# Weaving the first two projection tiles of a hybrid decoder layer and dividing their preparation anew among the engines

**Profile.** The page is one execution under the profiler, slowest core; times in us unless marked ns, Lnnn a source line. Parts: engine busy times, 40 slices in busy tenths (PEclk is TensorE's granted clock), DMA queues, the critical chain, the costliest instruction groups (busy, mean ns, idle before and its releaser), DMA issues.

```text
span 1076.5 us, 17801 instructions; the slowest of 8 cores (1067.7 to 1076.5 us)
## 1 busy us (share of the span) xinstructions
PE 894.2 (83%) x7566; PEld 468.7 (44%) x7566; DVE 427.6 (40%) x772; ACT 250.6 (23%) x473; POOL 98.9 (9%) x50
## 2 busy tenths in 40 slices
PE   3899798999999999999998897667766776766775
PEld 1585556867676766667555432111111111111112
DVE  7840268876777777686854411000000000000003
ACT  6312233243433334343432301000000000000010
POOL 6301111011111111111000000000000000000000
PEclk9899899999999999998998999999999999999998
DMA  9377662154443435352699999999999999999993
GB/s 284 104 211 247 220 193 89 61 145 138 126 132 113 137 118 165 118 165 79 190 331 334 330 333 329 336 319 349 325 338 327 326 342 326 342 331 328 341 329 133
DMA packets 72382, 255.31 MB, mean 237 GB/s; under 512 B 8304, under 2 KB 9584, under 8 KB 72304
## 3 DMA queue, kind: packets, MB, share of 16 engines
q1 hardware_dynamic: 72304, 254.19, 73.1%
HBM read 253.63 MB, written 0.52 MB: 236 GB/s over the span
## 4 chain that ended last, share of the span: by engine, by line
PE 45%; DMA 39%; DVE 11%; DVEq 2%; issue 1%; ACT 1%; POOL 0%; SPq 0%
DMA raw<-w_slots 39%; PE bank L1271 10%; PE bank L1286 6%; PE bank L1288 5%; PE bank L1287 5%; PE bank L1281 3%; DVE kbuf L893 1%; DVE H L1026 1%; DVE middle L964 1%; PE bank L1306 1%; PE bank L1592 1%; PE bank L1455 1%; PE bank L1620 1%; DVEq L857 1%; PE bank L1468 1%
## 5 line engine op out<-in xcount | busy, mean ns | idle before, releaser
L1271 PE MATMUL bank<-raw,H 128*64 128x512 f32 x704 | 189.0, 616 | 80.7 <-DMA raw<-w_slots 78.1
L1286 PE MATMUL bank<-H,whi 128*128 128x512 f32 x272 | 121.6, 447 | 25.2 <-DVE H L1026 12.3
L1271 PEld LDWEIGHTS bank<-raw,H 128*64 128x64 f32 x704 | 35.8, 135 | 223.3 <-DMA raw<-w_slots 187.4
L1264 PE MATMUL bank<-raw,G 128*64 128x512 f32 x352 | 94.8, 616 | 41.8 <-DMA raw<-w_slots 41.3
L617 POOL TENSOR_TENSOR wlo<-raw,whi 128x1024 fp32r<-128x1024 f32 x32 | 77.7, 2430 | 387.0 <-ACT whi L624 387.0
L1287 PE MATMUL bank<-H,whi 128*128 128x512 f32 x272 | 110.5, 406 | 0.0
L1288 PE MATMUL bank<-H,wlo 128*128 128x512 f32 x272 | 110.2, 405 | 0.0
L624 ACT ACTIVATE token_major<-bank 128x512 f32<-128x512 f32 x38 | 22.7, 597 | 371.0 <-PE bank L1271 370.9
L938 DVE TENSOR_TENSOR gate_n<-bank,rstd 128x256 f32<-128x256 f32 x11 | 4.7, 424 | 231.2 <-PE bank L1306 231.1
L1286 PEld LDWEIGHTS bank<-H,whi 128*128 128x128 f32 x272 | 53.1, 195 | 53.4 <-issue 20.2
L1271 PE MATMUL bank<-raw,H_own 128*64 128x512 f32 x320 | 75.7, 598 | 0.7 <-DMA raw<-w_slots 0.6
(11 more groups left out here) (244 smaller groups left out, 1159.2 us busy)
## 6 DMA issues: line engine op xcount, KB each, us to landing
raw<-w_slots SPq DMA_DIRECT2D x470, 512.0 KB, 18.6
X<-xT SPq DMA_DIRECT2D x8, 512.0 KB, 11.3
ups<-w_ups SPq DMA_DIRECT2D x8, 192.0 KB, 7.5
cst<-consts SPq DMA_DIRECT2D x1, 512.0 KB, 12.6
resid<-x_own SPq DMA_DIRECT2D x1, 512.0 KB, 19.8
out<-final SPq DMA_DIRECT2D x2, 256.0 KB, 2.2
mask_stage<-mask_f SPq DMA_DIRECT2D x1, 224.0 KB, 5.2
att_const<-att_cst SPq DMA_DIRECT2D x1, 104.0 KB, 6.0
```

What stands on the lines that cost most here:

```text
L1264: return PE.matmul(down_acc[c][heads[e], :], G2[t.index % 2][:, k, :], columns, start=t.index == 0 and k < 2, stop=t.index == NF - 1 and k ...
L1271: return PE.matmul(dense[BANK[s.tile]][heads[k_at % 2], :], tokens, columns, start=k_at < 2, stop=k_at >= t.slots * WM_K - 2)
L1286: PE.matmul(bank[:], hi, H[:, s.k, 0, :], start=s.tile_start, stop=False)
```

**Starting point.**

| what | before |
|---|---|
| median of the timed runs, us | 1089.55 |
| the profiled execution's own time, us | 1079.17 |
| its span on the slowest core, us | 1076.5 |
| PE / DVE / ACT / POOL busy, share of the span | 83% / 40% / 23% / 9% |
| chain that ended last: PE / DMA / DVE | 45% / 39% / 11% |
| ACT `whi<-raw`, 128x1024, mean of one | 1054 ns |
| DVE `wlo<-raw,whi`, 128x1024, at the start, mean of one | 1675 ns |
| decay's product on PE (L1356), in the chain | starts at 65.07 us |
| the narrow products behind it (L1281, x192), in the chain | 66.13 us, for 15.75 us |
| first query products (L1271), in the chain | start at 82.93 us |

**Computes.**

```python
D_MODEL, SEQ = 2048, 512

def rms_norm(x, g):
    x32 = x.astype(jnp.float32)
    y = x32 * lax.rsqrt(jnp.mean(x32 * x32, axis=-1, keepdims=True) + NORM_EPS)
    return (y * g.astype(jnp.float32)).astype(x.dtype)

def token_shift_mix(p, mu):
    prev = jnp.pad(p, ((0, 0), (1, 0), (0, 0)))[:, :-1]
    return p + (prev - p) * mu

def reference(x, ...):
    h = rms_norm(x, norm_mix[l])
    p = h @ w_in[l]
    q, k_att, v_att, rw, gate_a, gate_b = split_last(p, IN_SPLITS)
    rw = token_shift_mix(rw, tshift_mix[l])
    r, k, v, dw, da, dg = split_last(
        rw, (RWKV_WIDTH, RWKV_WIDTH, RWKV_WIDTH, DECAY_RANK, ICLR_RANK, GATE_RANK))
    y_attn = sliding_window_attention(q, k_att, v_att, attn_sinks[l])
    y_rwkv = rwkv7_time_mix(r, k, v, dw, da, dg, ...)     # decay and rate from tanh(dw), da
    merged = (jax.nn.sigmoid(gate_a) * (y_attn @ w_branch_attn[l])
              + jax.nn.sigmoid(gate_b) * (y_rwkv @ w_branch_rwkv[l]))
    x = x + merged @ w_out[l]
    h = rms_norm(x, norm_ffn[l])
    x = x + (jax.nn.silu(h @ ffn_gate[l]) * (h @ ffn_up[l])) @ ffn_down[l]
    return rms_norm(x, norm_final)
```

**Modification.** The low-rank tile and the first key tile become one phase, "first", with their slots in turn (low, key, low, key). ACT makes all 16 squares, each one step behind the rounded tokens, and the copies of the last 66 tokens (`H_own`); DVE adds the squares, starting eight steps behind, and takes the rests of all four weight slots; POOL has no part in either. The sum of squares is one product behind the four slots. The three narrow tiles get PSUM banks of their own. The first tile of attention values now comes ahead of the decay's products, and the constants are loaded behind the input.

```diff
--- before.py
+++ after.py
@@ -61,9 +61,8 @@
 WM_K = SLOT // WIDE
 RAW_RING, RAW_RING_LATE, PART_RING = 6, 31, 2
 SPLIT_LEAD = 3
-SQ_RING = 4
-SQ_BY_DVE = [k % 5 == 4 for k in range(KD)]
-SQ_BY_ACT = [k for k in range(KD) if not SQ_BY_DVE[k]]
+FIRST_PARTS = 4
+SQ_RING, SQ_LAG = 8, 8
 
 
 PAIR_GATES = [0, 1, 1, 1, 1, 1, 2, 0]
@@ -116,8 +115,7 @@
 def _plan():
 
     phases = {
-        "low": [_ws("low", 0)],
-        "key": _rwkv_tiles(0)[:1],
+        "first": [_ws("low", 0), _rwkv_tiles(0)[0]],
         "narrow": [_ws("dg", i, SHIFTED) for i in range(2)] + [_ws("katt", 0, KEYS)],
         "att_a": [_ws("vatt", 0, KEYS)],
         "att_b": [_ws("katt", 1, KEYS), _ws("vatt", 1, KEYS)],
@@ -151,7 +149,7 @@
 TILES = [t for tiles in PHASES.values() for t in tiles]
 TILE_AT = {(t.name, t.index): m for m, t in enumerate(TILES)}
 
-WOVEN = {("v", "gate", "k", "r"): "vggvgggkgggkrr", ("q", "v"): "qqqqvqqqqv", ("q", "r"): "qqqrqqqrqq"}
+WOVEN = {("v", "gate", "k", "r"): "vggvgggkgggkrr", ("low", "k"): "lklk", ("q", "v"): "qqqqvqqqqv", ("q", "r"): "qqqrqqqrqq"}
 
 
 def _stream(tiles):
@@ -186,8 +184,9 @@
 def _dense_banks():
 
     bank, before, last = {}, {}, {}
+    spare = {TILE_AT["dg", 0]: 2, TILE_AT["dg", 1]: 3, TILE_AT["katt", 0]: 4}
     for m in [m for m, t in enumerate(TILES) if t.name != "fd"]:
-        b = len(bank) % 2
+        b = spare.get(m, sum(x not in spare for x in bank) % 2)
         bank[m], before[m], last[b] = b, last.get(b), m
     return bank, before
 
...
@@ -380,9 +379,8 @@
 
     start = Arena(nc, scan_end)
     X = start("X", [KD, T_SEQ])
-    sq = [start(f"sq{i}", [T_SEQ]) for i in range(SQ_RING)]
-    sq_own = start("sq_own", [T_SEQ])
-    sqsum = [start(f"sqsum{i}", [T_SEQ]) for i in range(2)]
+    sq = [start(f"sq{i}", [T_SEQ]) for i in range(SQ_RING - 2)] + kbuf
+    sqsum = start("sqsum", [T_SEQ])
     H_keys = start("H_keys", [KD, KEYS])
     att = Arena(nc, prep_end)
     kT, vT = ([att(f"{n}{g}", [KEYS]) for g in range(STAGES)] for n in ("kT", "vT"))
@@ -424,7 +422,7 @@
         turned = banks[2:4]
         chain_in, chain_out = banks[2][:, 2 * P:3 * P], banks[2][:, 3 * P:4 * P]
         R = banks[3:8]
-        dense = banks[0:2]
+        dense = banks[0:2] + banks[4:7]
         down_acc = banks[4:8]
 
 
...
...
@@ -553,23 +552,20 @@
             for g in range(KD // 2):
                 sp.dma_start(X[:, 2 * g:2 * g + 2, :], xT[2 * g:2 * g + 2].rearrange("k p t -> p k t")
                              ).then_inc(x_loaded[g], 16)
-                if g == 0:
-                    load(0)
-                if g in (1, 3, 5, 7):
-                    load(g // 2 + 1)
-                if g == 4:
-                    sp.dma_start(cst[:], consts).then_inc(cst_loaded, 16)
-                    sp.dma_start(lowmu[:], low_mu).then_inc(cst_loaded, 16)
-                    sp.dma_start(cp[:], pair_cst).then_inc(cst_loaded, 16)
-            for n in range(KD // 4 + 1, RAW_RING):
+                if g in (0, 3, 5, 7):
+                    load((0, 3, 5, 7).index(g))
+            sp.dma_start(cst[:], consts).then_inc(cst_loaded, 16)
+            sp.dma_start(lowmu[:], low_mu).then_inc(cst_loaded, 16)
+            sp.dma_start(cp[:], pair_cst).then_inc(cst_loaded, 16)
+            for n in range(KD // 4, RAW_RING):
                 load(n)
             for p in range(2):
                 load_ups(p)
             for n in range(RAW_RING, FIRST_SLOT[TILE_AT["q", 0]]):
                 load(n)
             sp.wait_ge(h_lo, KD)
-            sp.wait_ge(own_ready, 2)
-            sp.wait_ge(sq_used, len(SQ_BY_ACT))
+            sp.wait_ge(own_ready, 1)
+            sp.wait_ge(keys_ready, 1)
             sp.wait_ge(ss_done, 1)
             sp.dma_start(mask_stage[:], mask_f32).then_inc(mask_loaded, 16)
             sp.dma_start(att_const[:], att_cst).then_inc(mask_loaded, 16)
@@ -606,12 +602,7 @@
         @block.gpsimd
         def _(pool):
 
-            G.memset(sqsum[0][:], 0.0)
-            for i in range(len(SQ_BY_ACT)):
-                pool.wait_ge(sq_act, i + 1)
-                G.drain()
-                G.tensor_tensor(sqsum[0][:], sqsum[0][:], sq[i % SQ_RING][:], ADD).then_inc(sq_used, 1)
-            for i in range(PART_RING, len(SPLIT_SLOTS)):
+            for i in range(FIRST_PARTS, len(SPLIT_SLOTS)):
                 part = i % PART_RING
                 pool.wait_ge(hi_ready, i + 1)
                 G.tensor_tensor(wlo[part][:], raw[RAW_AT[SPLIT_SLOTS[i]]][:], whi[part][:].bitcast(f32), SUB
@@ -699,23 +690,29 @@
                 copy(gbuf[p % 3][:], R[4][:, 0:OWN]).then_inc(gateup_read, 1)
 
 
+            def square(k):
+
+                if k > SQ_RING:
+                    act.wait_ge(sq_added, k - SQ_RING)
+                A.activation((sq[k % SQ_RING] if k else sqsum)[:], X[:, k, :], ACT.Square).then_inc(sq_ready, 1)
+
             act.wait_ge(eps_set, 1)
             copy(table_scratch[:], norm_eps)
             act.wait_ge(norms_loaded, 16)
+            for k in range(KD + 1):
+                if k < KD:
+                    act.wait_ge(x_loaded[k // 2], 16)
+                    copy(H[:, k, 0, :], X[:, k, :], norm_g[:, 0, k:k + 1]).then_inc(h_hi, 1)
+                if k in (0, 7, 13, KD):
+                    high_part((0, 7, 13, KD).index(k))
+                if k:
+                    square(k - 1)
             for k in range(KD):
-                act.wait_ge(x_loaded[k // 2], 16)
-                copy(H[:, k, 0, :], X[:, k, :], norm_g[:, 0, k:k + 1]).then_inc(h_hi, 1)
-                if k % 4 == 0 and k // 4 < PART_RING:
-                    high_part(k // 4)
-                if not SQ_BY_DVE[k]:
-                    i = SQ_BY_ACT.index(k)
-                    if i >= SQ_RING:
-                        act.wait_ge(sq_used, i - SQ_RING + 1)
-                    A.activation(sq[i % SQ_RING][:], X[:, k, :], ACT.Square).then_inc(sq_act, 1)
-            Fill("low", step).rest()
+                done = copy(H_own[:, k, :], X[:, k, T_SEQ - SHIFTED:T_SEQ], norm_g[:, 0, k:k + 1])
+            done.then_inc(own_ready, 1)
             act.wait_ge(ss_done, 1)
             A.activation(rstd[:], R[0][:], ACT.Sqrt, scale=1.0 / D_MODEL, bias=norm_eps).then_inc(rms_ready, 1)
-            Fill("key", step).rest()
+            Fill("first", step).rest()
 
             act.wait_ge(shaped, SHAPED_AT[TILE_AT["low", 0]] + 1)
             A.activation(low[0:DECAY_RANK, :], low[0:DECAY_RANK, :], ACT.Tanh).then_inc(low_ready, 1)
...
@@ -1018,43 +1016,39 @@
             V.memset(lnx_eps, LNX_EPS)
             V.drain().then_inc(eps_set, 1)
             V.memset(proj[:, 0:1], 0.0)
-            V.memset(sqsum[1][:], 0.0)
             fence()
+            def add_square(k):
+
+                dve.wait_ge(sq_ready, k + 1)
+                V.tensor_tensor(sqsum[:], sqsum[:], sq[k % SQ_RING][:], ADD)
+                V.drain().then_inc(sq_added, 1)
+
             dve.wait_ge(norms_loaded, 16)
             for k in range(KD):
                 dve.wait_ge(h_hi, k + 1)
                 V.scalar_tensor_tensor(H[:, k, 1, :], X[:, k, :], norm_g[:, 0, k:k + 1],
                                        H[:, k, 0, :].bitcast(f32), MUL, SUB).then_inc(h_lo, 1)
-                if SQ_BY_DVE[k]:
-                    V.tensor_tensor(sq_own[:], X[:, k, :], X[:, k, :], MUL)
-                    fence()
-                    V.tensor_tensor(sqsum[1][:], sqsum[1][:], sq_own[:], ADD)
-                    fence()
-                if k % 4 == 0 and k // 4 < PART_RING:
-                    low_part(k // 4)
-            fence()
-            dve.sem_inc(sq_dve, 1)
-            def own_tokens(tokens):
-
-                n = tokens.shape[-1]
-                V.tensor_tensor(tokens[:], X[:, :, T_SEQ - n:T_SEQ],
-                                norm_g[:, 0, :].unsqueeze(2).to_broadcast([P, KD, n]), MUL).then_inc(own_ready, 1)
-
-            own_tokens(H_own)
+                if k in (0, 7, 13):
+                    low_part((0, 7, 13).index(k))
+                if k > SQ_LAG:
+                    add_square(k - SQ_LAG)
+            low_part(FIRST_PARTS - 1)
+            for k in range(KD - SQ_LAG, KD):
+                add_square(k)
+            V.tensor_tensor(H_keys[:], X[:, :, T_SEQ - KEYS:T_SEQ],
+                            norm_g[:, 0, :].unsqueeze(2).to_broadcast([P, KD, KEYS]), MUL).then_inc(keys_ready, 1)
             dve.wait_ge(rms_ready, 1)
             V.reciprocal(rstd[:], rstd[:])
             fence()
             V.tensor_copy(rstd_two[:], spread_over(rstd[:, own], 2))
             V.drain().then_inc(rstd_ready, 1)
             dve.wait_ge(cst_loaded, 48)
-            Fill("low", step).rest()
-            own_tokens(H_keys)
-            Fill("key", step).rest()
+            Fill("first", step).rest()
+            Fill("narrow", step).rest()
             dve.wait_ge(rcol_done, 1)
-            V.tensor_copy(rstd_col[:], R[1][:, 0:2]).then_inc(rcol_ready, 1)
-            Fill("narrow", step).rest()
```

(38 more changed lines are left out.)

**Outcome.** The kernel now needs 1.3% less time.

The changed kernel is faster by 1.3%: ratio 0.9872, 95% interval 0.9845 to 0.9899, about 14 us of 1089.5. A second series of runs gave 0.9841 (0.9796 to 0.9886), medians 1074.97 against 1089.5 us. Ratios and medians leave out the slow executions, in which the cores of a die are granted a lower TensorE clock and end later (two of the changed kernel's first four timed runs, 1122.64 and 1107.16 us, which lift their plain median to 1091.39 us), but keep most of those in which two to six cores show a mean clock near 0.955.

The account below looks back on a forecast made before the run. DVE, slowed beside POOL, was taken to pace the start, with ACT next. Narrow tiles starting 11.5 us earlier should bring about 11 us to the end: 1089.5 - 11 = 1078.5 us; predicted 1078 us, between 1070 and 1087.

Parts of the forecast that it names:

- DVE paced the start because POOL worked beside it, and would return to 0.75 us: Rests of the tokens, before 56 us: 1320 ns each beside POOL's additions; without those 20.5 us, about 0.75 us an operation.
- ACT becomes the pace, the last tokens near 30 us: From 8.56 us ACT has 23.6 us of work left; last tokens leave it near 30 us, DVE about 1.5 us behind.
- the mean durations that were added up: ACT after its first weight slot: 15 copies of 710 ns, 16 squares of 614 ns, 3 weight slots of 1054 ns.
- The last two slots take some 14 us, the narrow tiles start at 44.5 us, 11.5 us earlier: From about 29 us, 48 products: 11 to 21 us by clock, some 14 us mixed; narrow tiles 44.5 instead of 55.97 us.
- The terms given: Start of the narrow tiles: two slots left at about 29 us, some 14 us for them, then the sum of squares.
- nothing before 56 us is bound by TensorE: Start of the kernel: up to 56 us TensorE's own work bounds nothing; DVE sets the pace.
- TensorE fills its waits with the key tile's first half: While tokens arrive, TensorE does half the key tile, leaving two slots, 48 products, at about 29 us.
- The spare banks hide the norm's latency: Behind the sum of squares: spare banks let the narrow tiles, 9.10 us, cover the norm's latency.
- The rest shifts as a whole: Queries, head pairs and final weight stream keep their order and shift together; about 11 us should reach the end.
- the way to the other side: ACT and DVE delay the sum, both last slots run at half clock, decay waits for the norm: 11.5 us gone, 1092 us.

**Why the prediction was right, and what it left out.**

The main cause: POOL no longer takes turns with DVE, so the tokens for the first products are ready 10 us earlier, and TensorE can use this because the sum of squares moved behind the key tile and the narrow tiles have banks of their own. The narrow tiles start at 41.75 instead of 56.06 us, and those 14 us reach the end (ratio 0.9872). None of the parts suffices: with POOL adding again the narrow tiles start at 49.76 us, 8.0 us of the 14.3 gone; with the additions on DVE alone, in the old order, they start at 56.5 us and the kernel takes 1.0026 of its time before. The other parts (the first tile of attention values ahead of the decay's products, the copies of the own tokens on ACT, the new order of the loads) were not tested by themselves.

- **DVE paced the start because POOL worked beside it, and would return to 0.75 us: right, as far as it goes.** The operation fell from 1320 to 751 ns, and with the additions back on POOL it took 1557 ns and the last tokens came 6.1 us later. The other 4.1 of the 10.2 us stay even then. The nearest reason, not tested by itself, is that DVE is rid of its own squares and their additions, three each, which kept it busy for 9.2 us before. The Trainium skill (SBUF — State Buffer, "Who interferes with whom") says that a DVE instruction with two SBUF inputs contends with a GpSimd instruction that reads SBUF, through a shared read interface, and calls the shared ports an exclusive lock. The traces agree: both engines' operations came 1.7 us apart, one for one.
- **ACT becomes the pace, the last tokens near 30 us: the time right, the pace only for the first ten tokens.** DVE's last rest of the tokens starts at 30.7 us in the mean. But ACT needed 1.13 us a token where the mean durations that were added up make 1.32 us, and from the tenth token on DVE set the pace, at 1.47 us, because an addition stood behind each rest: these seven additions were put at nothing. With a first weight slot that ACT finished at 10.57 us on the profiled core instead of 8.56 us, the errors nearly cancel, so the good time is partly luck. From these steps some 2 us (six tokens at 0.34 us, an estimate) lie in the place of the additions; no run moved them.
- **The last two slots take some 14 us, the narrow tiles start at 44.5 us, 11.5 us earlier: right in kind, a term mis-sized.** On five of the eight cores the two slots took 12.6 to 12.8 us, with a stretch at the lower of the two levels of the clock (on the profiled core steps of 0.43 us, 1.2 GHz, end at 33.9 us, and 0.23 us, 2.4 GHz, follows). On the other three they took 11.1 us, all at 0.23 us a step. From 20 to 28 us TensorE had waited for tokens on both kinds of cores (busy for 4.9 to 5.7 us on the five, 4.4 to 6.4 us on the three), so what parts them stays open. The terms given, 29 us, 14 us and 0.86 us for the sum, also make 43.9 us and not 44.5. The mean start was 41.75 us and the gain 14.3 us. That nothing before 56 us is bound by TensorE is misread: in the kernel before, the key tile's 48 products run without a gap from 44.93 to 55.85 us. The forecast does not hang on it, as it counts these products.
- **TensorE fills its waits with the key tile's first half: true, but small.** With the four slots in the order low, low, key, key the narrow tiles start only 3 to 4 us later, and 1.0 to 1.2% of the 1.3 to 1.6% are still gained. Behind the last tokens some 48 products are left in either order.
- **The spare banks hide the norm's latency: right, and worth about half of the gain at the queries.** Without them TensorE idled 5.36 us for the first read-out, and the queries started 7.5 us later on the two cores with full clock. That kernel took 1.0067 of the time before, but six of its cores ran at a lower clock, so what the banks are worth at the end is not shown.
- **The rest shifts as a whole: right.** 13.8 us at the queries, 13.1 us at the scores, 13.3 us at the products with the attention output, 14 us in the time.
- **The sum of squares held back by ACT and DVE, named as the way to the other side: it happened in small.** On the three of the eight cores with the 11.1 us TensorE waited for DVE's last addition, but for 0.15 us; on the profiled core the additions ended at 40.43 us, the last slot at 42.09 us. So a pass through the last two slots faster than these 11.1 us would gain nothing unless the additions end earlier too. When the sum keeps its old place, with the additions on DVE and without the spare banks and the weave, TensorE idled 10.49 us for it, and the whole gain was gone. That the place of the sum is a condition of the gain, the prediction did not say.

**What to carry to other kernels.**

An engine that is idle elsewhere is no free helper: where two engines finish one operation for one, work moved to the helper is paid by the other, here 0.57 us in the mean on each of 16 operations on the critical path. Work taken back costs as well: an addition behind each of DVE's operations made DVE the pace again, 1.47 us a token. When a producer gets faster, look at what stands next in the consumer's fixed order: a reduction that ends later, or a bank that waits for a scale factor, gives the gain back unless it is moved behind work that is ready. Compare profiles stage by stage, since the stream at the end differed by 4.5 us between two chips with the same kernel.

**What the runs showed of the hardware that was not expected.**

A single operation of POOL beside DVE is costly too: with the additions on DVE in the old order, two DVE additions of 0.69 us took 2.92 and 2.70 us while POOL made two subtractions on 1024 columns in 5.22 us.

TensorE's granted clock stayed between its two levels for a long stretch in the profiles of two of the variants. Windows of the kernel without spare banks, on cores 0 and 5 of the same execution (window, length, busy us and counts of PE, PEld, DVE, ACT and POOL, granted clock, DMA share, GB/s):

```profile
core 0: us, PE busy (x) PEld busy (x) DVE busy (x) ACT busy (x) POOL busy (x), PEclk, DMA share, GB/s
...
40.00:50.00 10.00, 4.25 (x64) 3.42 (x65) 9.30 (x9) 3.75 (x4) 0.00 (x0) 0.70 0.05 6
50.00:70.00 20.00, 20.00 (x276) 16.84 (x274) 7.16 (x21) 3.58 (x7) 0.00 (x0) 0.98 0.79 250
70.00:100.00 30.00, 28.63 (x194) 17.44 (x192) 2.77 (x5) 6.68 (x11) 4.82 (x2) 1.00 0.72 236
...
core 5: us, PE busy (x) PEld busy (x) DVE busy (x) ACT busy (x) POOL busy (x), PEclk, DMA share, GB/s
...
40.00:50.00 10.00, 4.36 (x60) 3.49 (x60) 9.37 (x8) 3.47 (x4) 0.00 (x0) 0.73 0.04 5
50.00:70.00 20.00, 20.00 (x246) 16.13 (x244) 5.42 (x18) 3.66 (x7) 0.00 (x0) 0.83 0.80 226
70.00:100.00 30.00, 29.18 (x181) 18.00 (x175) 2.58 (x6) 3.50 (x5) 4.79 (x2) 0.81 0.74 212
```

Both cores had waited alike from 40 to 50 us; then core 0 is granted 0.98 and 1.00, core 5 0.83 and 0.81, and core 5's split products come every 0.26 instead of 0.23 us. The Trainium skill (TensorE: Matmul & The Clock Gate, "Seeing it yourself") states a peak-current limit that takes a whole die to 13/16 of the clock, 0.8125. The level agrees with 0.81; that it holds for a whole die does not, since from 70 to 100 us cores 2 and 3 have 0.81 and cores 0 and 1 of the same die 1.00.

With the additions on POOL two cores showed it in the profile, with the changed kernel none in either of its two profiles. A mean clock of 0.94 to 0.967 on the lowest core stands in 5 of 5 executions without spare banks and in 7 of 10 with POOL adding, against 3 of 20 of the other variants, 3 of 31 of the kernel before and none of 12 of the changed kernel. Both variants have TensorE idle between 30 and 50 us, but so does the one with the additions on DVE in the old order, for 10.49 us, and it shows such a clock in one execution of ten; what brings it on stays open.
